# Weight pairs in four transfers of 512 KB in place of two of 1 MB

**Profile.** One profiled execution on the slowest core, in us unless ns is written; L12 is line 12 of the kernel. 1 busy time (PEld: TensorE's weight loads), 2 busy tenths in 40 slices (PEclk: granted clock), 3 DMA queues, 4 the chain that ended last, 5 costly groups with the idle time before them and its releaser, 6 DMA issues.

```text
span 881.6 us, 11694 instructions; the slowest of 8 cores (879.4 to 881.6 us)
## 1 busy us (share of the span) xinstructions
PE 733.6 (83%) x4241; PEld 313.2 (36%) x4241; DVE 179.0 (20%) x494; ACT 92.8 (11%) x234; POOL 7.1 (1%) x28
## 2 busy tenths in 40 slices
PE   3999999999999988777776996887787877667897
PEld 2356555553333344322222342222132322010565
DVE  0340243233101110021112312222222222000001
ACT  4010023110111000020001110000000000000000
POOL 2000000000000000000000000000000000000000
PEclk9999999999999999989997999889989888565999
DMA  8999999999999999999999999999999999999996
GB/s 266 344 351 343 340 345 339 343 342 348 346 346 345 343 336 348 349 345 345 348 336 345 345 350 342 346 345 337 346 349 346 336 346 336 344 347 339 316 333 214
DMA packets 26587, 297.73 MB, mean 338 GB/s; under 512 B 4759, under 2 KB 5340, under 8 KB 5732
## 3 DMA queue, kind: packets, MB, share of 16 engines
q1 hardware_dynamic: 25808, 295.85, 97.5%
q10 hardware_dynamic: 724, 1.14, 0.5%
HBM read 296.70 MB, written 0.26 MB: 337 GB/s over the span
## 4 chain that ended last, share of the span: by engine, by line
DMA 55%; PE 40%; DVE 2%; issue 1%; SPq 1%; ACT 1%; DVEq 0%; ACTq 0%
DMA raw<-w_pairs 40%; PE ps_acc L1017 23%; DMA raw<-w_singles 12%; PE ps_fold L1079 3%; PE ps_x L1207 3%; PE ps_x L1180 2%; PE ps_x L1031 2%; DMA x_tok<-x_token 1%; PE ps_x L1028 1%; DMA raw<-w_last 1%; PE ps_x L1095 1%; PE ps_x L1053 1%; SPq L447 1%; PE ps_x L1272 0%; PE ps_x L1274 0%
## 5 line engine op out<-in xcount | busy, mean ns | idle before, releaser
L1017 PE MATMUL ps_acc<-raw,op_x 128*34 128x512 f32 x704 | 182.2, 657 | 52.2 <-DMA raw<-w_pairs 48.6
L1017 PE MATMUL ps_acc<-raw,xn 128*34 128x512 f32 x576 | 136.1, 605 | 5.1 <-DMA raw<-w_pairs 4.1
L767 DVE COPY folded_in<-ps_acc 34x512 f32<-34x512 f32 (+2 forms) x59 | 39.9, 676 | 359.4 <-PE ps_acc L1017 260.9
L1017 PEld LDWEIGHTS ps_acc<-raw,op_x 128*34 128x34 f32 x704 | 43.0, 119 | 160.8 <-issue 159.8
L1014 PE MATMUL ps_acc<-raw,g_op 128*32 128x512 f32 x264 | 52.6, 872 | 28.3 <-DMA raw<-w_singles 23.0
L565 ACT COPY folded_in<-ps_acc 34x512 f32<-34x512 f32 (+2 forms) x59 | 33.3, 565 | 381.4 <-PE ps_acc L1017 282.1
L1079 PEld LDWEIGHTS ps_fold<-fold_two,folded_in 128*128 128x128 f32 x416 | 55.2, 206 | 50.3 <-issue 50.1
L1017 PE MATMUL ps_acc<-raw,op_b 128*34 128x512 f32 x256 | 63.0, 631 | 10.9 <-DMA raw<-w_pairs 10.9
L1079 PE MATMUL ps_fold<-fold_two,folded_in 128*128 128x34 f32 x416 | 60.9, 294 | 1.3 <-DVE folded_in L767 1.3
L1017 PEld LDWEIGHTS ps_acc<-raw,xn 128*34 128x34 f32 x576 | 31.0, 113 | 75.5 <-issue 74.4
L1017 PE MATMUL ps_acc<-raw,op_a 128*34 128x512 f32 x128 | 30.9, 624 | 13.7 <-DMA raw<-w_pairs 7.2
(11 more groups left out here) (235 smaller groups left out, 457.1 us busy)
## 6 DMA issues: line engine op xcount, KB each, us to landing
raw<-w_pairs SPq DMA_DIRECT2D x238, 1024.0 KB, 26.5
raw<-w_singles SPq DMA_DIRECT2D x40, 1024.0 KB, 12.2
x_tok<-x_token SPq DMA_DIRECT2D x2, 1024.0 KB, 10.3
raw<-w_last SPq DMA_DIRECT2D x1, 1152.0 KB, 9.7
raw<-w_last SPq DMA_DIRECT2D x2, 384.0 KB, 7.6
x_last<-x_token ACTq DMA_DIRECT2D x1, 512.0 KB, 11.0
params<-params ACTq DMA_DIRECT2D x1, 265.0 KB, 13.7
w_gate_in<-w_gate ACTq DMA_DIRECT2D x1, 128.0 KB, 17.3
```

The costliest lines, as they stand in the source:

```text
L767: nc.vector.tensor_copy(folded_in[64:64 + r, n % 2, 0:width], ps_acc[n % 2][64:64 + r, 0:width]).then_inc(evac_down, 1)
L1017: last = nc.tensor.matmul(acc[64 * half:64 * half + NQ, :], operand[name][:, k, :], w_k, start=(k < 2), stop=(k >= KT - 2))
```

**Starting point.**

| what | before |
|---|---|
| median of 3 runs | 883.79 us |
| span of the profiled execution, slowest of 8 cores | 881.6 us |
| spans of the eight cores | 879.4 to 881.6 us |
| tensor engine (PE) busy | 733.6 us, 83% |
| vector engine (DVE) busy | 179.0 us, 20% |
| scalar engine (ACT) busy | 92.8 us, 11% |
| DMA, bytes moved by the core | 297.73 MB, mean 338 GB/s |

**Task.**

```
xn = rmsnorm(h, g_pre_mix)
z = xn @ w_in + b_in
mq, mk, mv, mi, mf, mo, aq, ak, av, ga, gb = split_sections(z)
hm = mlstm_chunkwise(...)
ya = hm * sigmoid(mo)
yb = swa_sink_attention(aq, ak, av, sinks)
y = (sigmoid(ga) * (ya @ w_a) + sigmoid(gb) * (yb @ w_b)) @ w_out
h = h + rmsnorm(y, g_post_mix)
h = h + rmsnorm(conv_ffn(rmsnorm(h, g_pre_ffn), w_up, conv_w, conv_b, w_down), g_post_ffn)
```

**Patch.** A pair is laid out in memory by fourths: first the 16 KB runs of partitions 0, 4, 8, ..., then those of partitions 1, 5, 9, ..., and so on. Each fourth, 32 partitions of 16 KB, is one contiguous transfer of 512 KB, and the matmuls wait for 64 counts a pair. The singles, the slots and the conditions for a load are as they were.

```diff
+FOURTHS = 4
...
-    pairs = pairs.reshape(-1, 2, P // 2, 2, UNIT).transpose(0, 3, 2, 1, 4)
+    pairs = pairs.reshape(-1, 2, P // FOURTHS, FOURTHS, UNIT).transpose(0, 3, 2, 1, 4)
...
-    w_pairs, w_singles = given("w_pairs", SINGLE_FROM // 2 - 1, 2, P // 2, 2, UNIT), given("w_singles", N - SINGLE_FROM, P, UNIT)
+    w_pairs, w_singles = given("w_pairs", SINGLE_FROM // 2 - 1, FOURTHS, P // FOURTHS, 2, UNIT), given("w_singles", N - SINGLE_FROM, P, UNIT)
...
-            return pair_full[slot], 32 * (turn if slot == 0 else turn + 1)
+            return pair_full[slot], 16 * FOURTHS * (turn if slot == 0 else turn + 1)
...
-                for parity in range(2):
-                    sp.dma_start(raw[parity:P:2, slot:slot + 2, :], w_pairs[pair - 1, parity]).then_inc(pair_full[pair % PAIRS], 16)
+                for fourth in range(FOURTHS):
+                    sp.dma_start(raw[fourth:P:FOURTHS, slot:slot + 2, :], w_pairs[pair - 1, fourth]).then_inc(pair_full[pair % PAIRS], 16)
```

**Estimate beforehand.** The prediction took the weight stream, limited by shared memory, to bound the kernel. It added about 1 us for completions and 0 for closer reading to 883.8 us, giving 884.8 us, range 877 to 894.

**After the run.** The kernel needs nearly the same time, 0.26% more.

The changed kernel takes 885.85 us (median of 11 runs) against 883.51 us for the kernel before on the same chip: ratio 1.0026, 95% interval 1.0017 to 1.0034, so 2.3 us slower. The profiled execution has a span of 883.4 us on its slowest core, against 881.6 before.

A forecast was written before the change was run, and what follows sets the result against it.

The forecast's parts named there:

- The stream bounds the kernel and only its rate counts: Between 50 and 750 us: the weight stream's queue never runs dry, DMA share 0.99 or 1.00 at 342 to 347 GB/s.
- Same bytes, same frees, same moment at which a pair counts as full; issues cost nothing: Pair loads: 476 issues instead of 238 cost nothing on the path, as the issuing engine waits 492.6 us at frees.
- The price of a small packet, bounded at 97 ns from a mixed queue, 23 us in all: Completions of the pair transfers: 3,808 more small packets at about 97 ns, the second queue's mean, bounded at 23 us.
- The shared memory is the limit, so most of the engines' extra time hides and about 1 us stays: Pair stream: memory, not the engines, sets the rate, so of the 23 us bound about 1 us stays.
- the single units near the end ran at the same 344 GB/s: Sign from the singles: 344 GB/s despite twice as many, smaller data packets, taken to show shared memory as the limit.
- Reading closer together is worth nothing: Pair loads: sixteen engines read from a closer stretch of memory at a time; not priced from a row, given 0.
- The predicted 884.8 us: Whole kernel: 883.8 + 1 us, no measurable change; chances faster 0.28, same 0.36, slower 0.36.

The follow-up runs named there:

- the kernel with eighths: The changed kernel with each pair in eight contiguous transfers of 256 KB, every eighth partition each, in place of four: 1269.7 us, median of six executions.

**Why the prediction was right or wrong.**

The main cause of the 2.3 us is the DMA engines' own time for the completions of 238 more transfers. A completion is the small packet with which an engine counts up the semaphore at the end of its part of a transfer; each transfer has one on each of the 16 engines. The weight stream kept all 16 engines busy from 50 to 750 us (DMA share 0.99 to 1.00 before and after, 344 GB/s before and 341 after between 50 and 150 us). The data packets of 16 KB took the same time, 758.5 ns before and 758.9 after on the first chip, 761.8 and 761.9 on the second. What grew is the engines' time outside data packets: 3.9 to 6.2 ns for each 16 KB on the first chip, 3.9 to 6.7 on the second, as the completions went from one in four data packets to one in two. That is 9 to 11 ns for each completion on an engine, and its own record is 9 ns long. With 238 of them on every engine it is 2.2 to 2.6 us, and 2.3 us were measured.

- **The stream bounds the kernel and only its rate counts: right.** The time rose by what the rate lost: an engine needed 2.7 ns more for each 16 KB, all its time counted; this, times 15,232 data packets on 16 engines, is 2.6 us.
- **Same bytes, same frees, same moment at which a pair counts as full; issues cost nothing: right.** The issuing engine's wait for slots that the main matmul frees fell from 492.6 to 360.9 us, so time was left. Even with 952 issues of 256 KB, eight transfers a pair, the engines did not run dry: the DMA share stayed at 1.01.
- **The price of a small packet, bounded at 97 ns from a mixed queue, 23 us in all: ten times too high.** It is recorded at 9 ns. The average of that queue is mostly that of its packets of 832 bytes and more; its 131 completions alone took 10 ns each. A bound this loose carried nothing. The Trainium skill ("DMA: Bandwidth & Descriptors", "Anatomy of one DMA — SWDGE (gpsimd) path") calls the bubble of the semaphore write tiny, about one cycle, and essentially free. It says so of transfers issued by GpSimd; these are issued by SyncE, and here a completion is small, but at 9 to 11 ns on each engine not free in a stream that keeps the engines busy.
- **The shared memory is the limit, so most of the engines' extra time hides and about 1 us stays: wrong.** This is the step that failed. None of it was hidden: 238 times 9 ns is 2.1 us, and 2.3 us stayed. That the single units near the end ran at the same 344 GB/s was taken as a sign of a memory limit, but they have one completion on an engine for each MB as the pairs had, so they could not show what completions cost. Nor was the rate really the same: over all eight cores the singles moved 336 to 343 GB/s between 755 and 800 us, the pairs 344, and with all pairs in 8 KB rows it was 338 against 342. The records say more: about 45% of the 16 KB packets took the floor of 611 ns while the mean was 758, so something slows many packets; but the mean did not shrink when the completions took more of the engines' time, so none of that time came back. What slows them was not tried.
- **Reading closer together is worth nothing: right.** With the four transfers made from the old layout in memory, every other 16 KB, the cores' median span was 888.5 us against 889.0 for the changed kernel and 886.4 for the one before.
- **The predicted 884.8 us** is 1 us low, and it was called no measurable change, although the ratio's interval, 1.0017 to 1.0034, has no 1 in it. That it came so close was luck in part: the two errors, a price ten times too high and a hidden share of nearly all, nearly cancelled. With the recorded 9 ns and nothing hidden the sum would have been 883.5 + 238 x 0.009 = 885.6 us, against 885.85 measured.

**What to carry to other kernels.**

In a stream that keeps all DMA engines busy, count completions: each more transfer took 9 to 11 ns of every engine in the step from two to four a pair, and 13 ns, other costs included, with 8 KB rows. The other way nothing was won that could be seen: one transfer a pair took 886.4 us as two did, by the median of the cores' spans. Look also at how many rows a transfer has: with 128, 64 or 32 rows of 16 KB an engine gets eight, four or two data packets between two completions, and all were within 0.3%; with 16 rows it gets one, and that cost 20 to 43%. To price a small packet, read its own records rather than the average of a mixed queue.

**What the runs showed of the hardware that was not expected.**

The Trainium skill ("DMA: Bandwidth & Descriptors", "Rules for kernel authors") asks for 128 partitions and at least 1 MiB a transfer for the best rate. The runs agree only in part: 512 KB on 32 partitions cost 0.26%; 256 KB cost 1.9% on 32 partitions, 0.7% of it for the 8 KB rows, and 20% or 43% on 16. So the bytes alone do not decide.
- **8 KB rows cost against 16 KB rows.** At equal completions the cores' spans were 894.2 against 886.4 us, 7.8 us for 15,232 more data packets, or 8 ns for each on its engine; two 8 KB packets take at least 618 ns, one of 16 KB 611.
- **The rate of a core rose when others had ended.** In the kernel with eighths four cores ended between 1141.5 and 1176.4 us and four between 1247.3 and 1265.7. The slowest one moved 375 GB/s between 1150 and 1250 us, with 422 GB/s in one slice of the page, by the same singles that ran at 327 to 343 between 755 and 800 us in the kernel before on the same chip, beside seven other streams.
